# Recurrent layers with the second token tile mirrored, and one product for both tiles at seven levels

## The diff under test

The second tile of the recurrent layers is held in mirrored token order: its transposes are made with a matrix of ones on the other diagonal (`flip`) in place of the identity, both when x is turned and when the mixed result is turned back. The later half of a block then lies where the earlier one lies in the first tile. So the keys of both tiles fill one array of 512 columns and the queries of both another, and one product for each head serves both tiles. Two masks take the two tiles' parts from the same bank. The sums over the tokens, the causal mask, the positions and the norm's mean squares follow the mirrored order; the latter two are turned by a product of one column. For the norm of both layers ScalarE makes two weight pieces ahead of the root, where it had done so behind it in the first layer.

```diff
+        "flip": r + c == P - 1
+    mirror_masks = [mask.T for mask in masks[1:]]
 # plan of PSUM banks
-        level = [(f"hlev{n}_{layer}", T) for n in range(len(LEVELS) + 1)]
+        level = [(f"hlev{n}_{layer}", 1 if n else T) for n in range(len(LEVELS) + 1)]
 # TensorE
+            def mirror_column(name, column, ready, number):
+                pe.wait_ge(sem(ready), number)
+                pe.matmul(pair(name, 0)[:, 0:1], flip, column, start=True, stop=True).then_inc(sem("pair_full"), 1)
...
+                gemm(f"hf_{l}", f"hT_l{l}", between={
+                    0: lambda: turn_x(f"l{l}", range(2, 4)),
+                    2: lambda: mirror_column(f"msT_{l}", ms_rows[:, 1:2], "ms_rows_ready", l + 1)})
...
 def level(n):
-                    for t in range(T):
+                    for t in range(1 if n else T):
                         b = pair(f"hlev{n}_{l}", t)
                         for i in range(HG_HEADS):
                             at = (t * HG_HEADS + i) * P
-                            key, query = (n_X[n % 2], n_X[n % 2]) if n else (n_kT, n_qT)
+                            key, query = (n_X[n % 2][:, 0:512], n_X[n % 2][:, 512:1024]) if n else (n_kT, n_qT)
...
 # ScalarE
+                split_to(span[f"hf_{l}"][1] + 2)
                 factor(f"l{l}")
                 if l == 0:
-                    split_to(span["hf_0"][1] + 2)
...
-                    act.activation(X[:, :, 0, :], E[:, :, 0, :], ACT.Exp, scale=-1.0) \
+                    act.activation(X_key, E_key, ACT.Exp, scale=-1.0) \
...
-                    act.activation(X[:, :, 1, :], E[:, :, 1, :], ACT.Exp).then_inc(sem(f"level_exp_{l}"), 1)
+                    act.activation(X_query, E_query, ACT.Exp).then_inc(sem(f"level_exp_{l}"), 1)
...
 # VectorE, mean square of the two layers' norms
+                mean(ms_rows, ms, D, "ms_rows_ready")
+                copy_out(f"msT_{tag[1]}", 0, ms[:, 1:2], width=1)
+                dve.tensor_copy(ms[:, 0:1], ms_rows[:, 0:1]).then_inc(sem("ms_ready"), 1)
...
 def level_diff(n):
-                    middle = over(blocks(n_bT, half)[:, :, half - 1], 2, half)
-                    for side, source in enumerate((n_kb, n_bT)):
-                        dve.tensor_tensor(halves(n_E[n % 2], half)[:, :, side, :], halves(source, half)[:, :, side, :],
-                                          middle, ALU.subtract).then_inc(sem(f"level_diff_{l}"), 1)
+                    E_key, E_query = n_E[n % 2][:, 0:512], halves(n_E[n % 2][:, 512:1024], half)
+                    middle = grid(n_bT, half - 1, (512 + 1, T), (2 * half, 256 // half), (0, half))
+                    dve.tensor_tensor(E_key.rearrange("p (n s c) -> p s n c", s=2, c=half), keys_of(n_kb, half), middle,
+                                      ALU.subtract).then_inc(sem(f"level_diff_{l}"), 1)
+                    for t in range(T):
+                        ins = dve.tensor_tensor(E_query[:, :, 1 - t, :], queries_of(n_bT, half, t), middle_of(half, t),
+                                                ALU.subtract)
+                    ins.then_inc(sem(f"level_diff_{l}"), 1)
 
 def level_scale(n):
-                    part = halves(n_X[n % 2], half)[:, :, 1, :]
-                    mul(part, part, halves(n_qT, half)[:, :, 1, :], f"level_ready_{l}")
+                    X_query = halves(n_X[n % 2][:, 512:1024], half)
+                    for t in range(T):
+                        part = X_query[:, :, 1 - t, :]
+                        ins = dve.tensor_tensor(part, part, queries_of(n_qT, half, t), ALU.mult)
+                    ins.then_inc(sem(f"level_ready_{l}"), 1)
...
 def level_take(n):
+                    b = tiles(bank_of(f"hlev{n}_{l}", 0)[:, :], 4)
+                    masks = (level_masks[:, n * P:(n + 1) * P], mirror_masks[:, (n - 1) * P:n * P])
                     for t in range(T):
-                            dve.copy_predicated(to, mask, b).then_inc(sem("pair_read"), 1)
-                            dve.wait_ge(sem("pair_read"), told("pair_read"))
+                        ins = dve.copy_predicated(tiles(n_at[:, t * 512:(t + 1) * 512], 4), over(masks[t], 1, 4), b)
+                    ins.then_inc(sem("pair_read"), 1)
```

More of the change, by code:

```diff
@@ L76 @@
           ("window", T * 256), ("swa_cos", T * HD), ("swa_sin", T * HD), ("causal", T * 256), ("iota", CAP),
-          ("inv_freq", ROPE // 2)]
+          ("inv_freq", ROPE // 2), ("flip", P)]
 CONST_AT = {}
@@ L89, in constants @@
     query = [r + P * t for t in range(T)]
+    mirrored = [np.arange(P), TOKENS - 1 - np.arange(P)]
+    mirrored_key = np.concatenate(mirrored)[None, :]
     half = HD // 2
@@ L96, in constants @@
     parts = {
-        "le": r <= c, "ge": r >= c, "gt": r > c, "lt": r < c, "ident": r == c, "ones": np.ones((P, P)),
+        "le": r <= c, "ge": r >= c, "gt": r > c, "lt": r < c, "ident": r == c, "flip": r + c == P - 1, "ones": np.ones((P, P)),
         "window": np.concatenate([np.where(abs(q - key) <= WINDOW, 0.0, MASKED) for q in query], 1),
-        "causal": np.concatenate([np.where(key <= q, 0.0, MASKED) for q in query], 1),
+        "causal": np.concatenate([np.where(mirrored_key <= q[:, None], 0.0, MASKED) for q in mirrored], 1),
         "iota": np.broadcast_to(np.arange(CAP), (P, CAP)),
@@ L107, in constants @@
         masks.append((r // (2 * h) == c // (2 * h)) & (r % (2 * h) < h) & (c % (2 * h) >= h))
-    return np.ascontiguousarray(table), np.ascontiguousarray(np.concatenate(masks, 1).astype(np.int32))
+    mirror_masks = [mask.T for mask in masks[1:]]
+    return [np.ascontiguousarray(table)] + [np.ascontiguousarray(np.concatenate(m, 1).astype(np.int32))
+                                            for m in (masks, mirror_masks)]
 def counter():
@@ L171, in pair_plan @@
             ("gsc", 4), ("ssc0", 4), ("gst", 4), ("ssc1", 4), ("go", 4), ("sP0", 4), ("sP1", 4), ("so", 4),
-            ("soT", 4), ("goT", 4), ("mT", 4), ("hT_f1", 4), ("row_f1", 1)]
+            ("posT", 1), ("soT", 4), ("goT", 4), ("mT", 4), ("hT_f1", 4), ("row_f1", 1)]
     for layer in range(2):
-        level = [(f"hlev{n}_{layer}", T) for n in range(len(LEVELS) + 1)]
-        plan += [(f"hT_l{layer}", 4), (f"hb_{layer}", 2), (f"hkT_{layer}", 2), (f"ht_{layer}", 1),
+        level = [(f"hlev{n}_{layer}", 1 if n else T) for n in range(len(LEVELS) + 1)]
+        plan += [(f"hT_l{layer}", 4), (f"msT_{layer}", 1), (f"hb_{layer}", 2), (f"hkT_{layer}", 2), (f"ht_{layer}", 1),
                  (f"hqT_{layer}", 2), *level[0:4], (f"cT_{layer}", 3), *level[4:6], (f"hst_{layer}", 1),
@@ L349, in over, with grid @@
             return ap.to_broadcast(shape)
-        le, ge, gt, lt, ident, ones = (const(c) for c in ("le", "ge", "gt", "lt", "ident", "ones"))
+        def grid(a, at, *dims):
+            return bass.AP(a.tensor, a.offset + at, [list(a.ap[0]), *[list(d) for d in dims]])
+        le, ge, gt, lt, ident, ones, flip = (const(c) for c in ("le", "ge", "gt", "lt", "ident", "ones", "flip"))
+        mirror = (ident, flip)
         window, causal = tiles(const("window")), tiles(const("causal"))
@@ L375, in build @@
         c_gain = [tiny(5) for _ in range(2)]
-        ss, ms, root, rinv, rinv_q = tiny(2 * T), tiny(T), tiny(T), tiny(T), tiny(T)
+        ss, ms, root, rinv, rinv_q, ms_rows = tiny(2 * T), tiny(T), tiny(T), tiny(T), tiny(T), tiny(T)
         least_rest = tiny(1)
@@ L437, in build @@
         n_pq, n_vm = tiles(scratch(4608, 512)), tiles(scratch(6144, 1024))
+        mirror_masks = scratch(7168, len(LEVELS) * P).bitcast(I32)
         n_mqT, n_mkT = tiles(work(4096, 1024), 4), tiles(work(5120, 1024), 4)
@@ L837, in pair, with transpose_all @@
                 return pair_bank[j % 4]
-            def transpose_all(name, source, k_tiles, first=0, ready={}, banks=None):
+            def transpose_all(name, source, k_tiles, first=0, ready={}, banks=None, order=(ident, ident)):
                 for i in banks or range(-(-k_tiles // 2)):
@@ L848, in transpose_all @@
                             at = (k % 2) * TOKENS + t * P
-                            tr = pe.transpose(b[:, at:at + P], source(k, t), ident)
+                            tr = pe.transpose(b[:, at:at + P], source(k, t), order[t])
                     tr.then_inc(sem("pair_full"), 1)
@@ L863, in turn_x @@
             def turn_x(tag, banks):
-                transpose_all(f"hT_{tag}", natural(x), KD, ready={0: (x_ready[tag], 2), 2: (x_ready[tag], 4)}, banks=banks)
+                transpose_all(f"hT_{tag}", natural(x), KD, ready={0: (x_ready[tag], 2), 2: (x_ready[tag], 4)}, banks=banks,
+                              order=mirror if tag in ("l0", "l1") else (ident, ident))
+            def mirror_column(name, column, ready, number):
+                pe.wait_ge(sem(ready), number)
+                pe.matmul(pair(name, 0)[:, 0:1], flip, column, start=True, stop=True).then_inc(sem("pair_full"), 1)
             def keep_clock(count, to):
@@ L1022, in _ @@
```

(63 more changed lines are left out.)

## The program it belongs to

```python
def _hgrn2(q_raw, f_raw, i_in, g_raw, lower_bound, out_norm):   # 4 heads, 128 keys, 128 values
    ...
    f = lb + (1.0 - lb) * jax.nn.sigmoid(z)
    log_f = jnp.log(jnp.maximum(f, F_FLOOR))
    k = (1.0 - lb) * jax.nn.sigmoid(-z)
    ...
    def step(state, inp):
        b = jnp.cumsum(lfb, axis=2)
        diff = b[:, :, :, None, :] - b[:, :, None, :, :]
        decay = jnp.where(tri, jnp.exp(jnp.where(tri, diff, 0.0)), 0.0)
        attn = jnp.einsum('bhtd,bhsd,bhtsd->bhts', qb, kb, decay)
        o = jnp.einsum('bhts,bhsv->bhtv', attn, vb) + jnp.einsum('bhtd,bhdv->bhtv', qb * jnp.exp(b), state)
        ...

def second_block(x, positions, ...):
    for l in range(2):
        h = _rmsnorm(x, mix_norm[l])
        c_q, c_kv, k_pe, hq, hf, hi, hg = jnp.split(h @ w_in[l], splits, axis=-1)
        a = _mla(c_q, c_kv, k_pe, positions, ...)
        r = _hgrn2(hq, hf, hi, hg, lower[l], hg_out_norm[l])
        x = x + jnp.concatenate([a, r], axis=-1) @ w_out[l]
        ...                                   # dense network, or experts
```

## Baseline

| | |
|---|---|
| median of 3 runs | 1898.42 us (1898.35 to 1899.2) |
| the profiled execution, its own time | 1899.83 us |
| its span in the profile | 1897.9 us |
| granted TensorE clock, mean | 0.999 of full speed |
| TensorE products, busy | 1875.3 us, 99% of the span |
| VectorE, busy | 1523.3 us, 80% |
| ScalarE, busy | 1240.1 us, 65% |
| GpSimd, busy | 403.3 us, 21% |
| chain that ended last | TensorE 93%, VectorE 3%, GpSimd 1%, ScalarE 1% |

### One profiled run, no edit

The page is one execution under the profiler, slowest core; times in us unless marked ns, Lnnn a source line. Parts: engine busy times, 40 slices in busy tenths (PEclk is TensorE's granted clock), DMA queues, the critical chain, the costliest instruction groups (busy, mean ns, idle before and its releaser), DMA issues.

```text
span 1897.9 us, 26327 instructions
## 1 busy us (share of the span) xinstructions
PE 1875.3 (99%) x9450; PEld 1578.4 (83%) x9450; DVE 1523.3 (80%) x1649; ACT 1240.1 (65%) x1484; POOL 403.3 (21%) x206
## 2 busy tenths in 40 slices
PE   9999999999999999999999999999999999999997
PEld 6888888888898888878888888888888888888886
DVE  6745367777576887697699999999999999999997
ACT  6654444444644444464488888888888888888876
POOL 6856870001824000282450000000000000000000
PEclk9999999999999999999999999999999999999999
DMA  9534556665434676534599999999999999999994
GB/s 284 170 119 134 178 186 218 224 221 172 142 122 133 206 242 221 163 120 134 176 383 395 391 380 376 386 397 368 389 365 388 396 365 388 366 387 396 370 395 188
DMA packets 251397, 523.68 MB, mean 276 GB/s; under 512 B 9944, under 2 KB 58720, under 8 KB 251184
## 3 DMA queue, kind: packets, MB, share of 16 engines
q1 hardware_dynamic: 243408, 504.00, 74.2%
q10 hardware_dynamic: 5680, 11.61, 1.7%
q0 software_dynamic: 2224, 6.95, 1.1%
HBM read 507.19 MB, written 15.34 MB: 275 GB/s over the span
## 4 chain that ended last, share of the span: by engine, by line
PE 93%; DVE 3%; POOL 1%; ACT 1%; issue 1%; DMA 0%; SPq 0%; DVEq 0%; ACTq 0%
PE bank L726 25%; PE bank L728 24%; PE bank L727 24%; PE bank L1081 6%; PE bank L1084 3%; PE bank L1160 2%; POOL w_lo_sb L655 1%; PE bank L849 1%; PE bank L1345 1%; PE bank L822 1%; PE bank L828 1%; DMA arena<-in_w_in 0%; PE bank L990 0%; PE bank L967 0%; DVE arena L2050 0%
## 5 line engine op out<-in xcount | busy, mean ns | idle before, releaser
L1971 DVE TENSOR_TENSOR w_lo_sb<-arena,w_hi_sb 128x1024 fp32r<-128x1024 f32 x672 | 807.8, 1223 | 73.8 <-ACT w_hi_sb L1499 43.6
L1499 ACT ACTIVATE w_hi_sb<-arena 128x1024 fp32r<-128x1024 f32 x672 | 711.2, 1062 | 168.7 <-PE bank L728 168.0
L726 PE MATMUL bank<-w_hi_sb,left_sb 128*128 128x512 f32 (+1 forms) x1400 | 553.4, 395 | 2.8 <-POOL w_lo_sb L655 2.8
L728 PE MATMUL bank<-w_hi_sb,left_sb 128*128 128x512 f32 (+1 forms) x1400 | 542.3, 387 | 0.0
L727 PE MATMUL bank<-w_lo_sb,left_sb 128*128 128x512 f32 (+1 forms) x1400 | 541.5, 387 | 0.0
L1519 ACT ACTIVATE w_hi_sb<-arena 128x1024 fp32r<-128x1024 f32 (+1 forms) x269 | 278.2, 1052 | 299.8 <-PE bank L728 220.8
L655 POOL TENSOR_TENSOR w_lo_sb<-arena,w_hi_sb 128x1024 fp32r<-128x1024 f32 (+1 forms) x134 | 341.6, 2569 | 552.0 <-ACT w_hi_sb L1519 551.2
L726 PEld LDWEIGHTS bank<-w_hi_sb,left_sb 128*128 128x128 f32 x1400 | 263.1, 188 | 61.1 <-POOL w_lo_sb L655 7.6
L728 PEld LDWEIGHTS bank<-w_hi_sb,left_sb 128*128 128x128 f32 x1400 | 262.9, 188 | 54.9
L727 PEld LDWEIGHTS bank<-w_lo_sb,left_sb 128*128 128x128 f32 x1400 | 263.4, 188 | 50.9 <-issue 0.7
L726 PE MATMUL bank<-w_hi_sb,hid_hi_sb 128*128 128x512 f32 x656 | 257.3, 392 | 0.1
(11 more groups left out here) (356 smaller groups left out, 1687.5 us busy)
## 6 DMA issues: line engine op xcount, KB each, us to landing
arena<-in_moe_w_gate SPq DMA_DIRECT2D x112, 1024.0 KB, 7.9
arena<-in_moe_w_up SPq DMA_DIRECT2D x112, 1024.0 KB, 8.0
arena<-in_moe_w_down SPq DMA_DIRECT2D x112, 1024.0 KB, 7.7
arena<-in_w_in SPq DMA_DIRECT2D x45, 1024.0 KB, 5.1
arena<-in_w_ffn_in SPq DMA_DIRECT2D x22, 1024.0 KB, 5.1
arena<-in_w_out SPq DMA_DIRECT2D x12, 1024.0 KB, 5.1
arena<-in_w_ffn_out SPq DMA_DIRECT2D x11, 1024.0 KB, 4.8
arena<-in_dense_w_gate SPq DMA_DIRECT2D x11, 1024.0 KB, 5.4
```

The source lines that it names most:

```text
L726: pe.matmul(out, still[0], moving[0], start=start, stop=False)
L728: return pe.matmul(out, still[1], moving[0], start=False, stop=stop)
L1499: act.activation(expert_buffer(w_hi_sb, j), expert_piece(j % MOE_SUBS), ACT.Copy) \
L1971: dve.tensor_tensor(expert_buffer(w_lo_sb, j), expert_piece(j % MOE_SUBS), expert_buffer(w_hi_sb, j).bitcast(F32), ALU.subtract) \
```

## Forecast, written ahead of the run

The prediction took TensorE to bound the kernel, also in the gated-recurrence stage. From 1898.4 us it took 13.7 us of products, added 0.6 for one-column products and 4 for waits: 1889.3 us, range 1884.5 to 1894.0.

## Measured

About level: a run takes 0.43% more time than it did.

The changed kernel took 1905.6 us (median of 6 runs, 1904.54 to 1911.61) against 1898.64 us before (six runs, the three of the first table among them): ratio 1.0043, 95% interval 1.0033 to 1.0052. It is slower by about 7 us, where 9 us less had been forecast. The profiled execution is the slowest of the six, 1911.61 us with a span of 1909.2 us and a mean granted clock of 0.994; the others have 0.994 to 0.996. So the waits and the stretch at the lower clock that its trace shows may be longer than those of the median run.

What follows compares the result with a forecast made beforehand.

Steps and rivals of the forecast that it cites:

- the 4 us that had been set aside for new waits: New TensorE waits, a judgement: 1 to 1.5 us in the first layer, 2.5 to 3 in the second.
- a pair of operations in place of one costs 0.24 us more, 3.3 us a layer: VectorE's query differences and scalings: 256 elements take about 590 ns, so fourteen pairs a layer add 3.3 us.
- the slack gone by level 3: Level products: each further level TensorE comes about 1 us sooner, VectorE some 0.5 us later; second-layer waits were 2.5 us.
- All of it lies on the path that sets the end: Gated-recurrence stage: 28 fewer level products a layer save 6.9 us, 13.7 us over two layers, all on the path.
- this norm: Normalization of the latent columns: hangs on ScalarE, which VectorE awaits for 3.2 us; TensorE would reach it 2 us sooner.
- The flips and the columns: Transposes and one-column products: flips replace identities in transposes made anyway; three one-column products add perhaps 0.6 us.
- the way to the other side: VectorE, with 4 us operations beside GpSimd, limits both layers at every level: 1901 us; slower was given 0.04.

## Review

### Why the prediction was wrong

**The main cause.** Each level's query difference and scaling were made in two VectorE operations of 256 elements in place of one of 512, and while GpSimd makes its low parts each of them waits for a whole GpSimd operation. With the operations joined again and all else of the change kept, the kernel took 1895.3 us, 10.3 us less than the changed kernel's 1905.6; with the split put alone into the kernel before, it took 1908.8 us, 10.3 us more than before. Both ways the split accounts for the loss of 7 us and more. The forecast of 1889.3 us missed by 16.3 us; the split is 10.3 of them, and the other 6 are in the main savings of products that did not reach the end of the kernel, beyond the 4 us that had been set aside for new waits.

**The step that failed: a pair of operations in place of one costs 0.24 us more, 3.3 us a layer.** The prediction saw that VectorE would get slower, but worked the price out by a straight line through mean durations, 945 ns for 512 elements and 326 ns for 64. The 945 ns was a mean over fourteen operations whose shortest took 677 ns, whose median was 688 and whose longest took 2195: most ran in the quiet, some beside GpSimd. In the quiet a pair takes 0.75 us against 0.69, 0.06 us more; with GpSimd at work throughout it takes 4.05 to 5.15 us, about 2.0 to 2.6 us for each half. Differences and scalings of the first layer took 35.3 us after the change, and 26.2 us with the operations joined: 9 us, not 3.3. The Trainium skill, page "SBUF — State Buffer", section "SBUF: two separate sides", states the rule: the one that comes second blocks until the other's whole instruction has ended. By that rule the price of a split is counted in GpSimd operations (here 2.3 to 2.4 us each) and not in elements; the traces agree.

**Where it hurt: the forecast saw the slack gone by level 3, in the second layer above all.** The dear place was level 7, the last level, in both layers. GpSimd began the low parts of the output projection 0.6 us ahead of the last scaling, which had started first by 0.1 us before the change; the pair took 4.55 us in the first layer and 4.53 in the second, where the single operation had taken 0.69. With GpSimd held back until that scaling was done, and all pairs kept, the kernel took 1897.1 us, 8.5 us less than the changed kernel. The pairs of the other levels cost less: with GpSimd held back in the same way and the operations joined, the kernel took 1893.3 us, 3.9 us less again.

**What was not foreseen: the clock.** TensorE's pauses at level 7 were followed by a granted clock of 0.50 (1.2 GHz) for about 13 us in the first layer of the profiled run, the slowest of six. With nine further products that nobody reads put on TensorE ahead of its wait for the last scaling, the clock stayed at 1.00 there and the kernel took 1904.0 us, 1.6 us less. So the clock is the smaller part of the loss, and the intervals of the two kernels overlap a little, so that its size is not settled.

**"All of it lies on the path that sets the end": the 13.7 us of products.** The prediction took all that the 56 missing products had cost as time saved. TensorE was saved 12.4 us by its rows, but in the kernel with the joined operations, making the halved products twice, so that all 64 of a layer were there again, added only 4.7 us to the time. So only somewhat over a third of them lay on the path. The rest, 12.4 - 4.7 = 7.7 us, went mostly into waits: TensorE is idle for 28.2 us of the span with the products single and for 22.1 us with them doubled. In the first layer the chain that ended last runs for 14.7 us mainly through ScalarE and VectorE, the norm of the latent columns and its rotation among it, where it had been on TensorE. The prediction had named this norm, in the second layer, and priced all new waits at 4 us, the split's among them; without the split they are already more. A busy share of 99% was read as a bound, but a second chain, of VectorE and ScalarE, lay only a few us under it.

**What was right.** The flips and the columns are nearly free: with joined operations and doubled products the kernel took 1900.0 us, ratio 1.0007 to before, interval 0.9997 to 1.0016, and that still holds a scaling of level 7 caught by GpSimd (2.9 us in each layer). And the way to the other side that the prediction named, VectorE's operations beside GpSimd, came true in its main point, at 1905.6 us in place of 1901; a slower kernel had been given 4 chances in 100. It was not right in all: the limit was not at every level but at level 7 above all, and no level operation of VectorE took the 4 us that the prediction gives them: in the trace of before timeline rows of some 4 us hold two differences, and the longest single one took 2.9 us.

**What stays open.** With the joined operations and GpSimd held back together the kernel took 1893.3 us, inside the range that had been forecast for the change, but the 2 us between this and the joined operations alone lie inside overlapping intervals, so that what the last collision still costs is not shown. Nor is it shown which of the waits of VectorE and ScalarE takes the most of the saving that is still missing.

### What to carry to other kernels

Before an operation of VectorE on two SBUF operands is cut in two, look whether GpSimd works on SBUF at the same time, and price each piece at one GpSimd operation (2.0 to 2.6 us here), not by its elements; a mean duration in a group's row hides that there are two prices, so read single operations in the timeline. When an engine at 99% is relieved, follow the waits of the other engines through the stretch first: what it saves is worth only as much as the next chain lets through. Where a layout forces a split, a step in the other direction within one operation may keep it whole.

### What the runs showed of the hardware that was not expected

- VectorE and GpSimd passed each other one operation at a time: four operations of 256 elements took 9.20 us beside four GpSimd operations of 9.08 us; in the quiet a pair of them takes 0.75 us.
- Operands with a negative step cost nothing extra here: the joined scaling, which steps its output and one input so, took 0.69 us in the quiet, as the plain one of 512 elements.
- The granted clock fell to 0.50 (1.2 GHz) after 10 us in which TensorE had been busy for 6.4 us, with no single wait longer than 2.34 us; with the longest wait filled by products it stayed at 1.00.
